# Distance bias interleaved by key group, and position rows placed by POOL

**Profiler page.** The page is one execution under the profiler, slowest core; times in us unless marked ns, Lnnn a source line. Parts: engine busy times, 40 slices in busy tenths (PEclk is TensorE's granted clock), DMA queues, the critical chain, the costliest instruction groups (busy, mean ns, idle before and its releaser), DMA issues.

```text
span 439.0 us, 7494 instructions; the slowest of 8 cores (433.6 to 439.0 us)
## 1 busy us (share of the span) xinstructions
PE 377.7 (86%) x3174; PEld 256.0 (58%) x3174; DVE 179.5 (41%) x361; ACT 169.9 (39%) x294; POOL 91.9 (21%) x91
## 2 busy tenths in 40 slices
PE   0496999999999999998667657799999999999954
PEld 0464768688877778553223316578757666666500
DVE  4963153469459787421103798968200000000000
ACT  3731122136616895300102113477445545456400
POOL 2110000008720000000000237223244344445000
PEclk9988788888888888786665656688888888899988
DMA  8999999999999999999999999999999999999982
GB/s 238 331 333 329 342 341 334 325 330 328 343 342 339 345 340 342 315 345 346 342 333 349 312 336 314 337 340 338 341 329 325 318 339 336 348 343 320 324 317 83
DMA packets 23047, 142.83 MB, mean 325 GB/s; under 512 B 4689, under 2 KB 5346, under 8 KB 6151
## 3 DMA queue, kind: packets, MB, share of 16 engines
q1 hardware_dynamic: 11996, 83.27, 55.8%
q0 software_dynamic: 9216, 58.46, 39.3%
q10 hardware_dynamic: 1802, 0.63, 0.7%
HBM read 150.72 MB, written 0.28 MB: 344 GB/s over the span
## 4 chain that ended last, share of the span: by engine, by line
PE 66%; DMA 22%; DVE 4%; ACT 2%; SPq 2%; issue 1%; another core or an unknown queue 1%; POOL 0%; ACTq 0%; POOLq 0%; DVEq 0%
DMA ring<-in_tiles 16%; PE bank L748 14%; PE bank L441 12%; PE bank L455 8%; PE bank L758 7%; DMA slot<-in_peer_v,rows_once 7%; PE bank L794 5%; PE bank L427 3%; PE bank L428 3%; PE bank L431 3%; PE bank L771 1%; DVE ring_lo L1074 1%; SPq L396 1%; ACT rowsT L1004 1%
## 5 line engine op out<-in xcount | busy, mean ns | idle before, releaser
L748 PEld LDWEIGHTS bank<-consts,slot 128*128 128x128 f32 x512 | 66.3, 158 | 28.9 <-issue 25.6
L1004 ACT COPY rowsT<-bank 128x512 f32<-128x512 f32 x128 | 67.8, 592 | 38.7 <-PE bank L748 27.4
L748 PE MATMUL bank<-consts,slot 128*128 128x128 f32 x512 | 74.7, 309 | 5.5 <-issue 2.7
L427 PE MATMUL bank<-h_hi,w_hi 128*128 128x256 f32 x128 | 41.4, 323 | 21.3 <-DVE ring_lo L1074 21.3
L794 PE MATMUL bank<-slot,acted 128*32 128x512 f32 x256 | 40.4, 682 | 7.5 <-DMA slot<-in_peer_v,rows_once 7.4
L427 PEld LDWEIGHTS bank<-h_hi,w_hi 128*128 128x128 f32 x128 | 29.3, 229 | 28.7 <-DVE ring_lo L1074 17.9
L1428 DVE TENSOR_TENSOR acted<-acted,own_weight 128x32 f32<-128x32 f32 x32 | 5.4, 220 | 96.1 <-ACT acted L1018 96.1
L839 ACT CAST w_hi<-ring 128x1024 fp32r<-128x1024 f32 x24 | 24.3, 1044 | 52.1 <-DMA ring<-in_tiles 50.1
L1488 POOL DMA_INDIRECT slot<-in_peer_v,rows_once x32 | 32.5, 1014 | 48.6 <-PE bank L748 32.3
L428 PE MATMUL bank<-h_lo,w_hi 128*128 128x256 f32 x128 | 40.4, 315 | 0.0
L431 PE MATMUL bank<-h_hi,ring_lo 128*128 128x256 f32 x128 | 40.1, 313 | 0.0
(11 more groups left out here) (291 smaller groups left out, 520.0 us busy)
## 6 DMA issues: line engine op xcount, KB each, us to landing
ring<-in_tiles SPq DMA_DIRECT2D x76, 1024.0 KB, 27.6
xT<-in_xT SPq DMA_DIRECT2D x4, 512.0 KB, 7.5
small<-in_small SPq DMA_DIRECT2D x1, 922.0 KB, 24.4
bias<-bias_rows ACTq DMA_DIRECT2D x4, 128.0 KB, 14.6
slot<-in_peer_v,rows_once POOLq DMA_INDIRECT x32
slot<-in_peer_u,rows_once POOLq DMA_INDIRECT x28
out<-y_rows SPq DMA_DIRECT2D x1, 256.0 KB, 2.0
consts<-in_const SPq DMA_DIRECT2D x1, 193.0 KB, 14.6
```

The lines of the kernel that those rows point to most:

```text
L427: pe.matmul(dst, hi[:, at], h_hi[:, c], start=(c == 0), stop=False)
L748: mm = pe.transpose(bank[:, b, P * (c % 4):P * (c % 4 + 1)], slot[SLOT_OF[n]][:, P * c:P * (c + 1)], eye)
L1004: act.copy(rowsT[:, i % TURNED, 4 * b:4 * (b + 1)].rearrange("p c r -> p (c r)"), bank[:, b])\
```

**Timings so far.**

- time, median of 3 runs: 442.62 us (442.21 to 443.4)
- the profiled execution's own time: 440.93 us
- its span, slowest core (all cores): 439.0 us (433.6 to 439.0)
- TensorE matmul busy: 377.7 us, 86%
- VectorE, ScalarE, POOL busy: 179.5, 169.9, 91.9 us
- moved by DMA: 142.83 MB in 23047 packets, mean 325 GB/s
- mean granted TensorE clock of that core: 0.793

**Computes.**

```python
def compress(k, pe, w1, w2):
    ch = k.reshape(b_, t_ // CMP_STRIDE, CMP_STRIDE, g_, dh)
    blocks = jnp.concatenate([ch[:, :-1], ch[:, 1:]], axis=2) + pe
    ...
    hid = gelu(jnp.einsum('bngf,gfh->bngh', flat, w1))
    return jnp.einsum('bngh,ghd->bngd', hid, w2)
...
def head_bias(dist):
    bb = tab[rel_bucket(dist)].transpose(2, 0, 1)
    return bb.reshape(NSA_KV, NSA_REP, dist.shape[0], dist.shape[1])
...
s_c = jnp.einsum('bqgrd,bngd->bgrqn', qb, kc) + head_bias(dist_c)
...
s_s = jnp.einsum('bqgrd,bgqnsd->bgqrns', qb, k_sel) + bias_s
...
s_w = jnp.einsum('bqgrd,bkgd->bgrqk', qb, kw_b) + head_bias(dist_w)
```

**Change tried.** The four key groups' bias rows are made by four matmuls of 4 heads each, on partitions 0, 32, 64 and 96 of the bank. Four ScalarE copies place them side by side, so that a position's four groups are adjacent; the store and the four loads follow this order, and a token's 256 x 4 values are now one run of 4 KB. VectorE reads the bias by steps of four values. The position rows are loaded as one run of 512 bytes a partition into a buffer of their own, and POOL copies them to their places.

```diff
-        bias = sb("bias", B + 8 * K, [P, KV, T])
+        bias = sb("bias", B + 8 * K, [P, T, KV])
...
-        rows_sb = sb("rows_sb", H + 2 * K, [HEADS, SPAN])
+        rows_sb = sb("rows_sb", B + 4 * K, [REP, SPAN, KV])
+        pe_rows = sb("pe_rows", H + 2 * K, [P, 2 * KV, PAIRS])
...
-                pe.matmul(bank[0:HEADS, 6, 0:SPAN], par("rel", BUCKETS + 1), con("bucket", BUCKETS + 1), start=True,
-                          stop=True).then_inc(bias_rows_done, 1)
+                for g in range(KV):
+                    mm = pe.matmul(bank[32 * g:32 * g + REP, 6, 0:SPAN], par("rel", BUCKETS + 1)[:, REP * g:REP * (g + 1)],
+                                   con("bucket", BUCKETS + 1), start=True, stop=True, skip_group_check=True)
+                mm.then_inc(bias_rows_done, 1)
...
-                pe.wait_ge(bias_rows_out, 1)
+                pe.wait_ge(bias_rows_out, KV)
...
-            pe.wait_ge(act_rows_in, 32)
+            pe.wait_ge(zeroed, 4)
...
-            act.dma_start(kv_pair[:, :, P:P + PAIRS], pe_in).then_inc(act_rows_in, 16)
+            act.dma_start(pe_rows[:], pe_in).then_inc(act_rows_in, 16)
...
-            act.copy(rows_sb[:], bank[0:HEADS, 6, 0:SPAN]).then_inc(bias_rows_out, 1)
-
-            act.wait_ge(bias_rows_out, 1)
-            act.dma_start(bias_rows, rows_sb[:]).then_inc(bias_stored, 16)
+            for g in range(KV):
+                act.copy(rows_sb[:, :, g], bank[32 * g:32 * g + REP, 6, 0:SPAN]).then_inc(bias_rows_out, 1)
+
+            act.wait_ge(bias_rows_out, KV)
+            by_head = bass.AP(bias_rows.tensor, 0, [[KV * SPAN, REP], [1, KV * SPAN]])
+            act.dma_start(by_head, rows_sb[:].rearrange("p m g -> p (m g)")).then_inc(bias_stored, 16)
...
-                skewed = bass.AP(bias_rows.tensor, r * SPAN, [[1, OWN], [REP * SPAN, KV], [1, T]])
-                act.dma_start(bias[OWN * r:OWN * (r + 1)], skewed).then_inc(bias_in, 16)
+                skewed = bass.AP(bias_rows.tensor, r * SPAN * KV, [[KV, OWN], [1, T * KV]])
+                act.dma_start(bias[OWN * r:OWN * (r + 1)].rearrange("p t g -> p (t g)"), skewed).then_inc(bias_in, 16)
...
-            dve.tensor_tensor(cmp_bias[:], bias[:, :, OWN_AT::-CMP_STRIDE], along(con("cmp_valid"), KV, NCMP), ALU.add)\
+            dve.tensor_tensor(cmp_bias[:], bias[:, OWN_AT::-CMP_STRIDE].rearrange("p n g -> p g n"),
+                              along(con("cmp_valid"), KV, NCMP), ALU.add)\
...
-            dve.tensor_tensor(bias[:], bias[:], along(con("valid"), KV, T), ALU.add).then_inc(bias_ready, 1)
+            dve.tensor_tensor(bias[:], bias[:], over(con("valid"), T, KV), ALU.add).then_inc(bias_ready, 1)
...
-                link(dve.tensor_tensor(probs[:, g], src, along(bias[:, g, ::-1], 2, T), ALU.add))
+                link(dve.tensor_tensor(probs[:, g], src, along(bias[:, ::-1, g], 2, T), ALU.add))
...
+            pool.wait_ge(act_rows_in, 32)
+            pool.tensor_copy(kv_pair[:, :, P:P + PAIRS], pe_rows[:]).then_inc(zeroed, 1)
             w_s = par("sg_w").rearrange("p (h t) -> p h t", h=SG_HEADS)
```

**Outcome.** The kernel needs nearly the same time, 0.32% less.

The changed kernel takes 440.9 us (median of 37 runs, 439.02 to 445.1) where the kernel before takes 442.35 us (37 runs): the ratio is 0.9968, with a 95% interval of 0.9955 to 0.9981. That is 1.4 us faster, between 0.8 and 2.0 us. The forecast of 441.7 us, 0.9 us faster, lies within that.

A forecast was written before the change was run, and what follows sets the result against it. The prediction took full DMA engines and a busy TensorE to bound the kernel where the change acts. From 442.6 us it took 0.9 us for fewer pieces, with the added work absorbed: 441.7 us, range 440.3 to 443.4.

The forecast's parts named there:

- DMA bound, with TensorE's delays absorbed: From 45 to 100 us DMA engines and TensorE are full; a short TensorE delay at 52 us is absorbed, saved transfer time counts.
- 0.9 us from fewer pieces, by the queue's share: Queue q10: 3.1 us against 1.9 us for its bytes; of 1802 packets about 1280 go, saving 0.9 us.
- small pieces also take time from the transfers beside them: On the DMA engines, small pieces may cost their neighbours too; no size given; faster by over 0.3% had chance 0.38.
- The bias's part of the saving: Bias read cut from 512 pieces of 1 KB to 128 of 4 KB, counted within the 0.9 us saved.
- 1.4 us more of TensorE for three more matmuls: At 52 us, three more bias matmuls of about 0.47 us each add 1.4 us of TensorE, expected to be absorbed.
- No other duration for the strided bias: VectorE reads the interleaved bias in 16-byte steps in the attention; no change of duration expected.
- The forecast's way to a slower end: Strided reads double VectorE's adds, some 4 us; with TensorE's 1.4 us a quarter is not absorbed: 444.0 us; slower 0.15.

**Why the forecast held, and where its steps were off.**

The main cause of the 1.4 us is the position load: 1024 pieces of 64 bytes on DMA engines that are full all the time. With the position rows alone changed, the kernel measured 0.75 us faster (0 to 1.5) at the same granted clock, and the eight cores' mean rate from 15 to 50 us rose from 329.9 to 337.0 GB/s: 0.25 MB, or 0.7 us at 340 GB/s. That time alone just touches no change; it is the rate that shows the cause. With the bias alone changed the rate there stayed at 331.3 GB/s; with both halves changed it was 338.5. Further loads of the same bytes show the price of small pieces. Eight more from ScalarE, in 64-byte pieces, added 5.7 us to the packet time of all 16 engines, 0.7 us each; in 512-byte pieces 2.2 us, 0.3 us each. The kernel became 13.5 us and 2.3 us slower by them, and 10.3 us slower by eight loads in 64-byte pieces put between the weight tiles. The 13.5 and the 10.3 us include stalls: the engine that issued such loads was held for 20 us and more in a single DMA issue. So the end price of a lone load in 64-byte pieces is not measured; it lies under 1.29 us if the stall adds to it. The section "Specifications" of the Trainium skill's page "DMA: Bandwidth & Descriptors" gives 512 bytes as the least size for full rate; the traces agree in direction, with 0.7 us of packet time for 64 KB in 64-byte pieces against 0.3 us in 512-byte pieces.

**DMA bound, with TensorE's delays absorbed.** Borne out as far as the runs reach. On core 3 the DMA share was 0.97 to 1.00 from 45 to 224 us before and after, and TensorE's faster work there turned into waits for tiles: 18.4 us instead of 13.3 us. Against it stands that the chain of work that ended last ran to 66% through TensorE and to 22% through DMA in the kernel before (clock 0.793), and to 35% and 51% in the changed one (0.879). The kernels with one half of the change each were measured at the clock of the kernel before (median 0.89 in all three), so they hold the clock out. For the 1.4 us itself the clocks of the kernel before are known for one execution only; a share of the clock in it is not excluded.

**0.9 us from fewer pieces, by the queue's share.** Right in its sum for the kernel, 1.4 us (0.8 to 2.0), and on the low side. The step took what the packets of ScalarE's queue cost beyond their bytes at the bulk rate, 1.2 us, and spread it over all 1802 packets. The recorded packet time of this queue fell from 3.1 to 2.4 us (mean of the cores, each rounded to 0.4 us), so 0.7 us; with the position rows alone changed it fell to 3.0 us only, so these differences are hardly above the rounding. Meanwhile the bytes moved from 15 to 150 us rose by 0.57 MB, 1.7 us at 340 GB/s. That small pieces also take time from the transfers beside them, which the forecast named as possible and put no size to, would account for the difference; how much of it they take is not shown.

**The bias's part of the saving.** Open in the time, seen in the transfers. With the bias alone changed the ratio is 1.0003 (0.9976 to 1.003), so from 1.1 us faster to 1.3 us slower. But the eight cores' mean rate from 70 to 120 us, around its read, rose from 330.2 to 334.2 GB/s, and from 330.6 to 334.0 where the position rows had been changed already: 0.2 MB, an estimated 0.5 to 0.6 us. With the 0.75 us of the position rows that comes near the 1.4 us of both. Each rate is that of one execution. The landing of the bias fell from 14.6 to 9.0 us, and nothing waited for it.

**1.4 us more of TensorE for three more matmuls.** Wrong, and harmless. Its 0.47 us is that of one instruction, and the one matmul before is two of them, busy for 0.8 us; and the matmuls do not add up: the four of 4 columns are busy for 0.7 us together. By form, from 50 to 60 us, in the kernel before (instructions | busy us, mean ns of one | idle before):

```profile
L472 PE MATMUL bank<-consts,small 33*16 33x288 f32 x2 | 0.8, 466 | 0.0
```

And in the changed kernel:

```profile
L474 PE MATMUL bank<-consts,small 33*4 33x288 f32 x8 | 0.7, 402 | 0.0
```

All eight instructions, of 402 ns each, start within 0.2 us on four different groups of output partitions, so they overlap. That 0.7 us is less than 0.8 us is the clock's (0.94 against 0.81 from 50 to 80 us): an unchanged matmul beside them went from 489 to 426 ns an instruction.

**No other duration for the strided bias.** Wrong. VectorE's four adds went from 0.68 to 1.10 us, and ScalarE's copies came to 2.7 us in place of 0.39 us. The forecast's way to a slower end was just this, at twice the duration (4 us more); 1.7 us of it came true, and the kernel with the bias alone changed shows no loss that can be measured (1.0003), though one of up to 1.3 us would fit.

**What to carry to other kernels.**

Where the DMA engines are full throughout, price a side load by its pieces: 64 KB took 0.7 us of packet time in 64-byte pieces and 0.3 us in 512-byte pieces, and an idle engine can put the values in place (0.90 us of POOL, for which nothing waited). Going from 1 KB to 4 KB pieces raised the rate a little and gained nothing that the time could show, and the layout it needs has its price on the engines that read it. To test such a price, repeat the load, and then look at how long the engine that issues it is held: in the kernels here with more loads in 64-byte pieces ScalarE or SyncE stalled in issuing, and the time measured the stall too. And compare halves of a change with their partner, not only the first kernel with the last: two effects of opposite sign hid the bias's rate from 80 to 105 us.

**What the hardware showed that was not expected.**

- An engine can be held by its own DMA issues. With several loads of 1024 small pieces outstanding, single issues of ScalarE took 22.36 and 20.99 us instead of 0.63 us. With two such loads issued 11 and 24 us before, its next store took 10.58 us to issue instead of 0.34 us. With such loads between the weight tiles SyncE took 21.0 us for one tile.
- Beside a deep queue of 1 MB tiles three loads of 64 KB in 64-byte pieces took 39 to 50 us each to land from ScalarE's queue, but eight in line with the tiles 9.5 to 28 us (core 3). There the queue was less deep as well: from 60 to 110 us a tile landed in 13.9 us instead of 30.1 us.
- Reading one operand in 16-byte steps made a VectorE add of 128 x 512 float32 take 1.10 us instead of 0.68 us.
- Four matmuls onto different groups of 32 output partitions took no longer together than one: 0.7 us at a clock of 0.94 and 0.8 us at 0.81.
